# Two transformer blocks in split fp32: another order of matmuls in the projections, later inverse roots, another start and end

**Profile.** One profiled execution on the slowest core, in us unless ns is written; L12 is line 12 of the kernel. 1 busy time (PEld: TensorE's weight loads), 2 busy tenths in 40 slices (PEclk: granted clock), 3 DMA queues, 4 the chain that ended last, 5 costly groups with the idle time before them and its releaser, 6 DMA issues.

```text
span 1062.4 us, 18504 instructions
## 1 busy us (share of the span) xinstructions
PE 1050.5 (99%) x7128; PEld 960.9 (90%) x7128; DVE 769.4 (72%) x945; ACT 580.5 (55%) x810; POOL 184.0 (17%) x209
## 2 busy tenths in 40 slices
PE   9999999999999999999999999999999999999997
PEld 8899999998888888899888888999999988888887
DVE  5799875648999996468777765666665687787552
ACT  5745799346656554367544454546566365444442
POOL 0300000222321220022322220010000223222200
PEclk9999999999999999999999999999999999999999
DMA  8744366645766757466766575654444466664751
GB/s 258 217 141 157 120 206 200 229 159 160 197 183 174 196 158 222 137 193 190 195 179 192 148 204 164 221 181 154 159 148 154 136 170 195 190 193 140 213 166 40
DMA packets 289747, 186.97 MB, mean 176 GB/s; under 512 B 6703, under 2 KB 286326, under 8 KB 289686
## 3 DMA queue, kind: packets, MB, share of 16 engines
q1 hardware_dynamic: 289566, 186.02, 59.7%
q10 hardware_dynamic: 120, 0.09, 0.0%
HBM read 184.94 MB, written 1.08 MB: 175 GB/s over the span
## 4 chain that ended last, share of the span: by engine, by line
PE 92%; DVE 3%; ACT 2%; DMA 1%; SPq 1%; issue 0%; ACTq 0%; DVEq 0%
PE psum L1794 36%; PE psum L1831 20%; PE psum L1795 18%; PE psum L1787 4%; PE psum L1789 4%; PE psum L1788 4%; DVE wl L1213 1%; PE psum L1890 1%; PE psum L1857 1%; PE psum L1891 1%; PE psum L1892 1%; ACT wh L567 1%; PE psum L2077 1%; DMA raw<-in_w_in 1%; PE psum L2105 1%; ACT parts L601 1%
## 5 line engine op out<-in xcount | busy, mean ns | idle before, releaser
L1794 PE MATMUL psum<-parts,wh 128*128 128x512 f32 x1628 | 576.9, 399 | 0.0
L1213 DVE TENSOR_TENSOR wl<-raw,wh 128x2048 fp32r<-128x2048 f32 (+3 forms) x210 | 415.3, 1995 | 107.6 <-ACT wh L567 107.4
L1795 PE MATMUL psum<-parts,wl 128*128 128x256 f32 x1628 | 457.2, 281 | 0.0
L1794 PEld LDWEIGHTS psum<-parts,wh 128*128 128x128 f32 x1628 | 306.0, 188 | 76.3 <-DVE wl L1213 0.5
L567 ACT ACTIVATE wh<-raw 128x2048 fp32r<-128x2048 f32 (+3 forms) x211 | 330.0, 1584 | 47.2 <-PE psum L1789 36.1
L1795 PEld LDWEIGHTS psum<-parts,wl 128*128 128x128 f32 x1628 | 307.6, 189 | 0.1
L1831 PE MATMUL psum<-parts,wh 128*128 128x256 f32 x1376 | 252.3, 285 | 0.2 <-DVE wl L1213 0.2
L1831 PEld LDWEIGHTS psum<-parts,wh 128*128 128x128 f32 x1376 | 214.7, 192 | 3.1 <-issue 2.0
L1831 PE MATMUL psum<-parts,wl 128*128 128x256 f32 x688 | 194.3, 283 | 0.0
L924 ACT ACTIVATE page_q<-psum 128x512 f32<-128x512 f32 x68 | 40.6, 597 | 167.4 <-PE psum L1795 167.4
L1831 PEld LDWEIGHTS psum<-parts,wl 128*128 128x128 f32 x688 | 131.9, 192 | 0.0
(11 more groups left out here) (244 smaller groups left out, 947.2 us busy)
## 6 DMA issues: line engine op xcount, KB each, us to landing
raw<-in_ffn_w_in SPq DMA_DIRECT2D x88, 512.0 KB
raw<-in_w_in SPq DMA_DIRECT2D x24, 1024.0 KB
raw<-in_w_up SPq DMA_DIRECT2D x48, 512.0 KB
raw<-in_w_mix_in SPq DMA_DIRECT2D x20, 1024.0 KB
raw<-in_ffn_w_out SPq DMA_DIRECT2D x32, 448.0 KB
raw<-in_w_down SPq DMA_DIRECT2D x24, 512.0 KB
raw<-in_ffn_w_out SPq DMA_DIRECT2D x16, 512.0 KB
raw<-in_w_attn_br SPq DMA_DIRECT2D x4, 1024.0 KB
```

What stands on the lines that cost most here:

```text
L1213: dve.tensor_tensor(place(wl, u), place(raw, u), place(wh, u).bitcast(F32), ALU.subtract).then_inc(rest, 1)
L1794: mm(ps, w, both.rearrange("p h t -> p (h t)"), start=first, stop=False)
L1795: return mm(ps[:, 0:T], wl[:, slot, w0:w0 + P], both[:, 0, :], start=False, stop=last)
```

**Old kernel.**

| | before |
|---|---|
| device time, median of 3 | 1060.05 us (1059.98 to 1060.81) |
| the profiled execution: time / span | 1064.18 us / 1062.4 us |
| TensorE busy | 1050.5 us (99%), 7128 matmuls |
| VectorE / ScalarE / GpSimd busy | 769.4 / 580.5 / 184.0 us |
| the chain that ended last | TensorE 92%, VectorE 3%, ScalarE 2% |
| 512-column matmuls of the projections, L1794 | 1628, mean 399 ns |
| 256-column matmuls beside them, L1795 | 1628, mean 281 ns |

**Reference program.**

```python
xn = _rmsnorm(x, ffn_norm)                       # block 1
up = xn @ w_up                                   # 1024 -> 2 * 3072
g = _causal_dwconv(up[..., :3072], ffn_conv_w, ffn_conv_b)
x = x + (gelu(g) * up[..., 3072:]) @ w_down      # 3072 -> 1024
...
x = x + 0.5 * (silu(gate) * up) @ ffn1_w_out     # block 2: gate, up = rms_norm(x) @ ffn1_w_in, 2 * 2816
...                                              # two attentions, gates, w_o
x = x + 0.5 * (silu(gate) * up) @ ffn2_w_out
return rms_norm(x, final_norm)
```

**Change tried.** The matmuls of both output halves are put together: 512 columns for half 0, 512 for half 1, then the two of 256. In the down projection two neighbouring blocks of the contraction are put together in the same way, in one bank. `spread_inv` is issued inside the second unit, and `key_spread` between the halves of unit 6. The first weight unit is rounded after four of eight activation tiles, and TensorE takes two passes of unit 1 ahead of the last pass of unit 0. Four filler matmuls instead of two run at the start, as soon as `ones` is set; later ones are reduced. At the end each tile is scaled by its gain as it is completed, and the four output tiles are shared between ScalarE and VectorE.

```diff
-        fin_banks = [banks[1], banks[3], banks[5], banks[0]]
+        fin_banks = [banks[1], banks[3], banks[5], banks[4]]
@@ SyncE, stores
-                    sp.wait_ge(fin_copied, 2 * h + i + 1)
+                    sp.wait_ge((fin_copied, fin_copied_d)[i], h + 1)
@@ ScalarE, start
-            gained_high(0, 8)
+            gained_high(0, 4)
             round_unit(0)
+            gained_high(4, 4)
@@ ScalarE, end
-            for f in range(4):
-                act.wait_ge(fin_turned, f + 1)
-                h, i = f // 2, f % 2
-                act.activation(xtok[:, i, h * 512:(h + 1) * 512], fin_banks[f][:, :], ACT.Copy, scale=rms[:, i:i + 1]).then_inc(fin_copied, 1)
+            for h in range(2):
+                act.wait_ge(fin_turned, 2 * h + 1)
+                act.activation(xtok[:, 0, h * 512:(h + 1) * 512], fin_banks[2 * h][:, :], ACT.Copy, scale=rms[:, 0:1]).then_inc(fin_copied, 1)
@@ GpSimd, start
+            pool.memset(ones[:, :], 1.0).then_inc(consts, 1)
             pool.memset(ident[:, :], 0.0).then_inc(pool_seq, 1)
-            pool.memset(ones[:, :], 1.0).then_inc(consts, 1)
@@ VectorE
+            norm_diag(0)
             rest_half(1, 1, rest, rounded, 2)
-            norm_diag(0)
+            def final_tile(k):
+                dve.wait_ge(read_d, READ_BY["D"][group(U["DN3"])] + k + 1)
+                dve.tensor_scalar(page_g[:, k, :], x[:, k, :], param("final_norm_2", k), None, ALU.mult).then_inc(xn_done, 1)
                     add(c)
+                    if name == "DN3":
+                        final_tile(c)
-            for k in range(K):
-                dve.wait_ge(read_d, READ_BY["D"][group(U["DN3"])] + k + 1)
-                dve.tensor_scalar(page_g[:, k, :], x[:, k, :], param("final_norm_2", k), None, ALU.mult).then_inc(xn_done, 1)
             dve.wait_ge(root_done, 7)
             dve.reciprocal(rms[:, :], rms[:, :]).then_inc(inv_done, 1)
+            dve.wait_ge(inv_done, 7)
+            for h in range(2):
+                dve.wait_ge(fin_turned, 2 * h + 2)
+                dve.tensor_scalar(xtok[:, 1, h * 512:(h + 1) * 512], fin_banks[2 * h + 1][:, :], rms[:, 1:2], None,
+                                  ALU.mult).then_inc(fin_copied_d, 1)
@@ TensorE
+            def both_halves(u, base, both, t0=0, ks=range(K), before=None):
+                for k in ks:
+                    if before:
+                        before(k)
+                    w = [k * 256 + s * P for s in range(2)]
+                    for s in range(2):
+                        mm(banks[base + s], wh[:, u % RING, w[s]:w[s] + P], both[:, t0 + k, :, :].rearrange("p h t -> p (h t)"),
+                           start=(k == 0), stop=False)
+                    for s in range(2):
+                        ins = mm(banks[base + s][:, 0:T], wl[:, u % RING, w[s]:w[s] + P], both[:, t0 + k, 0, :],
+                                 start=False, stop=(k == K - 1))
+                return ins
             def split_pair(u, base, i3=0, both=xx, t0=0):
                 unit_ready(u, i3)
-                split_half(u, 0, base, both, t0)
-                split_half(u, 1, base, both, t0).then_inc(mm_done, 1)
+                both_halves(u, base, both, t0).then_inc(mm_done, 1)
@@ up_first_two
-                split_pair(u + 1, RING_BASE[1], 0, both, t0)
+                both_halves(u + 1, RING_BASE[1], both, t0, range(2))
                 spread_inv(n)
+                both_halves(u + 1, RING_BASE[1], both, t0, range(2, K)).then_inc(mm_done, 1)
@@ start
-            keep_clock(2)
+            pe.wait_ge(consts, 1)
+            keep_clock(4)
+            pe.wait_ge(consts, CONSTS)
...
-                if e % 2:
-                    keep_clock(e)
+                if e == 1:
+                    keep_clock(1)
...
+            pe.wait_ge(early_round, 1)
+            half_pair(1, 0, (0, 1), **raw_parts)
             unit_ready(0)
...
@@ unit 6
-            key_spread()
             dots(4)
-            pair(6)
+            pair(6, between=key_spread)
@@ ffn_down
+                        for two in range(0, nk, 2) if c < 7 else ():
+                            ks = range(two, min(two + 2, nk))
+                            for k in ks:
+                                if c == 0 and r == 2:
+                                    pe.wait_ge(lo_done, lows + k0 + k + 1)
+                                mm(ps, wh[:, u % RING, w0 + k * P:w0 + k * P + P],
+                                   hidden[:, k0 + k, :, :].rearrange("p h t -> p (h t)"), start=(k0 + k == 0), stop=False)
+                            for k in ks:
+                                ins = mm(ps[:, 0:T], wl[:, u % RING, w0 + k * P:w0 + k * P + P], hidden[:, k0 + k, 0, :],
+                                         start=False, stop=(k0 + k == sum(pieces) - 1))
```

More of the change, by code:

```diff
@@ L333, in build @@
         lam_ready = sem("lam_ready")
-        fin_turned, fin_copied, stored = sem("fin_turned"), sem("fin_copied"), sem("stored")
+        fin_turned, fin_copied, fin_copied_d, stored = sem("fin_turned"), sem("fin_copied"), sem("fin_copied_d"), sem("stored")
         block = ctx.enter_context(nc.Block())
@@ L997, in _ @@
             norm_high(2)
+            round_unit(U["PR"] + 2)
             for m in range(2, 4):
                 evac(group(U["PR"]) + m, page_g[:, 2 * m:2 * m + 2, :])
-            round_unit(U["PR"] + 2)
             for m in range(4):
@@ L1822, in unit_ready, with half_pair @@
                 pe.wait_ge(rest, u + 1 + 3 * i3)
-            def half_pair(u, s, passes=(0, 1, 2), before=None, high=xh, low=xl, t0=0):
+            def half_pair(u, s, passes=(0, 1, 2), before=None, high=xh, low=xl, t0=0, final=2):
                 for k in range(K):
@@ L1831, in half_pair @@
                         ins = mm(bank(group(u))[:, s * T:(s + 1) * T], w, (low if j == 1 else high)[:, t0 + k, :],
-                                 start=(k == 0 and j == 0), stop=(k == K - 1 and j == passes[-1] and 1 in passes))
+                                 start=(k == 0 and j == 0), stop=(k == K - 1 and j == final))
                 return ins
@@ L1866, in first_pairs, with pair @@
                     split_half(v, 1, OUT_BASE[m], both, t0).then_inc(mm_done, 1)
-            def pair(u, i3=0, free=True, parts=(xh, xl, 0)):
+            def pair(u, i3=0, free=True, parts=(xh, xl, 0), between=None):
                 unit_ready(u, i3)
@@ L1875, in pair @@
                 half_pair(u, 0, **x_parts)
+                if between:
+                    between()
                 half_pair(u, 1, **x_parts).then_inc(mm_done, 1)
@@ L1922, in up_first_two, with input_ready @@
                 pe.wait_ge(signal, readers[before + (2 if n == 3 else 1)])
-                split_half(u, 0, RING_BASE[0], both, t0, lambda k: pe.wait_ge(ux_low, 8 * UNSCALED[n] + k + 1), range(6))
-                split_half(u, 1, RING_BASE[0], both, t0, ks=range(6))
-                split_half(u, 0, RING_BASE[0], both, t0, lambda k: pe.wait_ge(ux_low, 8 * UNSCALED[n] + k + 1), (6, 7))
+                def input_ready(k):
+                    pe.wait_ge(ux_low, 8 * UNSCALED[n] + k + 1)
+                both_halves(u, RING_BASE[0], both, t0, range(6), input_ready)
+                both_halves(u, RING_BASE[0], both, t0, (6,), input_ready)
+                split_half(u, 0, RING_BASE[0], both, t0, input_ready, (7,))
                 sum_added(n)
-                split_half(u, 1, RING_BASE[0], both, t0, ks=(6, 7)).then_inc(mm_done, 1)
+                split_half(u, 1, RING_BASE[0], both, t0, ks=(7,)).then_inc(mm_done, 1)
+                unit_ready(u + 1)
+                pe.wait_ge(signal, readers[before + (4 if n == 3 else 3)])
+                both_halves(u + 1, RING_BASE[1], both, t0, range(2))
                 spread_inv(n)
-                pe.wait_ge(signal, readers[before + (4 if n == 3 else 3)])
-                split_pair(u + 1, RING_BASE[1], 0, both, t0)
+                both_halves(u + 1, RING_BASE[1], both, t0, range(2, K)).then_inc(mm_done, 1)
             def first_normed(u, n):
@@ L1988, in keep_clock @@
                     mm(turn_bank[:, 0:T], wh[:, u % RING, 0:P], wh[:, u % RING, 0:T], start=True, stop=True)
-            pe.wait_ge(consts, CONSTS)
             def keep_clock(n):
@@ L2019, in _ @@
                 mm(bank(0)[0:72, 0:T], wh[:, 0, w[k]], hl[:, 16 + k, :], start=False, stop=False)
+            raw_parts = dict(zip(("high", "low", "t0"), unscaled(0)))
+            pe.wait_ge(early_round, 1)
+            half_pair(1, 0, (0, 1), **raw_parts)
             unit_ready(0)
@@ L2023, in _ @@
             ins.then_inc(mm_done, 1)
-            raw_parts = dict(zip(("high", "low", "t0"), unscaled(0)))
             pe.wait_ge(early_half, 1)
-            half_pair(1, 0, **raw_parts)
+            half_pair(1, 0, (2,), **raw_parts)
+            pe.wait_ge(rounded, 2)
+            spread_inv(0)
+            half_pair(1, 1, (0, 1), **raw_parts)
             unit_ready(1)
-            spread_inv(0)
```

(13 more changed lines are left out.)

**After the run.** New time over old: 0.9939, so faster.

| | before | after |
|---|---|---|
| device time, median (8 runs each) | 1060.43 us (1059.45 to 1063.02) | 1054.18 us (1052.38 to 1058.07) |
| the profiled execution: time / span | 1064.18 / 1062.4 us | 1053.47 / 1051.6 us |
| TensorE busy | 1050.5 us | 1041.9 us |
| matmuls on TensorE | 7128 | 7126 |

The ratio is 0.9939, with a 95% interval from 0.9923 to 0.9955: the changed kernel is faster by about 6.3 us (1060.43 - 1054.18), or 0.6%. The profiled execution of before took 3.75 us more than its median, so the two spans, 10.8 us apart, overstate the gain.

What follows compares the result with a forecast made beforehand. TensorE, busy for 99% of the span, was taken to bound the kernel. Order 1 + gaps 2.3 + end 2.6 + start 0.5 = 6.4 us off 1060.05 gave 1053.6 us, range 1046 to 1058.

Steps and rivals of the forecast that it cites:

- the order of the columns: Both projections: a second 512 put between a 512 and its 256, about 1,590 couples changed; 1 us off, several either way.
- two gaps on TensorE: TensorE's waits for the key diagonal (1.6 us) and inverse-root diagonal (1.4 us): 2.3 of 3.0 us counted as saved.
- the end: After the last add: tiles scaled earlier, about 1.5 us, and last scalings split between two engines, about 1.1 us; together 2.6 us.
- the start: Kernel start: first unit rounded sooner and filler matmuls dropped, partly offset by four fillers ahead of first transposes; 0.5 us.
- this gap: TensorE's three waits for the inverse-root diagonal, 1.4 us, with the product moved behind ready matmuls.
- The key gap: TensorE's 1.6 us wait for the key diagonal, to be closed by moving its product behind ready matmuls.
- The term for scaling tiles early: Kernel end: with seven tiles scaled earlier, the first transposes follow the last matmul; about 1.5 us saved.
- The term for sharing the last tiles between two engines: Kernel end: the last two ScalarE scalings, 1.16 us in sequence, split between two engines; about 1.1 us saved.
- The way to the other side: Two 256s in sequence expose the second weight load by 4 ns per couple, costing 6.4 us; time 1060 us.

**Why the prediction was right, and which terms were mis-sized.**

The forecast was 1053.6 us, from four terms: 1 us for the order of the columns, 2.3 us for two gaps on TensorE, 2.6 us for the end, 0.5 us for the start. The measured 1054.18 us lies 0.6 us from it, but the total held by luck, as terms off in opposite directions made up for each other: the change without the new order took 1052.95 us against 1061.22, 8.3 us less, where the other three terms make 5.4 us, and the order brought nothing on top.

**The main cause: the inverse root is spread later in the up projections.** (TensorE spreads the diagonal with the inverse roots over the partitions, now after the first couples of the second unit instead of ahead of them; a couple is one matmul of 512 columns and the one of 256 that goes with it.) Done alone in the kernel before, the late root gave 1055.47 us against 1061.29 us (ratio 0.9947, 0.9929 to 0.9965); undone alone in the changed kernel, it gave 1058.56 us where the changed kernel takes 1054.18. The step that failed was to price this gap at its waits, 1.4 us in three. The waits are the smaller part.

In the old order a projection goes on, after the entry where the root is spread, at one of two rates: 100 us of the third up projection held 568 matmuls in the profile of the kernel before and 579 with the late root alone, all at a granted clock of 1.00. Those are about 353 and 347 ns per couple from start to start, and 6 to 7 ns times about 530 couples make more than 3 us for an up projection with its down projection. The second pair shows it whole: from its third unit to its last couple it took 167.13 us before (504.84 to 671.97) and 163.97 us with the late root alone (503.13 to 667.10). With TensorE held up for the diagonal at the entry, the kernel before came out slow in all three projections of its profile and, with only its end edited, slow in two and fast in one; that the same code can go either way also fits its spread from 1055.66 to 1065.50 us. With the late root the three up projections started fast in both profiles of the old order that have it. The edit takes the wait away and puts the two matmuls that spread the root between couples, both at once; which of the two counts wasn't run apart, and why a restart picks one rate or the other stays open. In the changed kernel itself the late root saves something else: with the root put back its rate stays at 576 per 100 us, and the 4.4 us go with 2.1 us of waits and, in eight of twelve executions, a mean granted clock of 0.995 or 0.997, where seven of eight of the changed kernel had 0.998 or more.

The two profiles of before and after put the gain in the same place. The changed kernel is 0.95 us ahead at the sums of the first up projection (259.13 and 258.18 us), 9.39 us ahead at the last sums (1053.34 and 1043.95 us), and 10.8 us ahead at the end.

**The order of the columns** was put at 1 us, with several us either way. Alone it gave 1060.21 us against 1061.22 (ratio 0.9992, 0.9980 to 1.0005), so the small term came out about right, but the traces show a gain and a loss behind it, and the forecast had only one of the two. The traces of before and after, 1.41 and 1.39 us for four couples, had pointed to some 8 us for it; the late root alone gives 1.39 us in the old order too. The new order has a rate between the two, 576 per 100 us in the third up projection, and kept it after the waits in every profile that has it. Against that, the waits for the inverse root grew from 1.4 to 2.1 us with the order alone, and a wait can also cost clock: in that profile TensorE stood at a granted clock of 0.50 (1.2 GHz) from 870 to 872 us, right behind a 0.70 us wait for the inverse root. On top of the rest of the change the new order brings nothing that could be resolved: with everything but the order the kernel took 1052.95 us, with it 1054.18, and the intervals of the two ratios overlap.

**The key gap**, the wait for the key diagonal, was sized at its 1.6 us, of which most was counted. TensorE gained less, since the weights of a later unit weren't there. This is the timeline of the changed kernel at 65 us:

```profile
65.05 0.50 PE L1852 MATMUL psum<-parts,wh 128*128 128x256 f32 x2 [0.93 <-DVE wl L1213]
```

VectorE goes through its chain of top-64 steps there until it makes that rest from 62.71 us. A wait of 0.93 us that the kernel before didn't have took most of the gain. By the one-column sums of the two traces the changed kernel was 0.34 us ahead before the gap (41.03 and 40.69 us), 2.21 us ahead behind it (58.74 and 56.53 us) and 1.13 us ahead behind the new wait (72.03 and 70.90 us), so about 0.8 us stayed.

**The end** was put at 2.6 us. From the first of the last sums to the end of the span it took 9.06 us before (1053.34 to 1062.4) and 7.65 us after (1043.95 to 1051.6), so 1.4 us went. The term for scaling tiles early (1.5 us) was about right. The term for sharing the last tiles between two engines (1.1 us) was wrong: counted from the end of the last transposes, the scaling ended after 1.17 us (1046.65 to 1047.82) instead of 2.17 us (1057.43 to 1059.60), but the span ended no sooner for it: from the end of the last transposes to its end it took 4.97 us before and 4.95 us after. The four stores are issued on one queue, which took 2.06 us before and 1.82 us after and was done 0.36 us behind the last scaling before and 1.12 us behind it after, and from the end of the issue to the end of the span it took 2.4 us before (1059.96 to 1062.4) and 2.7 us after (1048.94 to 1051.6). That the queue is the limit is read from these rows; no run had the stores on two queues. With the end alone the kernel took 1059.60 us (ratio 0.9993, 0.9975 to 1.0011), too wide an interval to tell 1.4 from 2.6 us, but in its trace the same stretch takes 7.66 us (1049.84 to 1057.5), again 1.4 us less than before.

**The start** was put at 0.5 us, and the traces show 0.55 us: the transposes of the parameters begin at 25.50 us before and at 24.95 us after. At 41 us 0.34 us of it were left. Neither the start nor the key gap was run alone.

**The way to the other side**, a second 256 that exposes its weight load by 4 ns, didn't come: two 256s in sequence take 0.39 to 0.40 us where one takes 0.28, so the second starts 0.11 to 0.12 us after the first, like the 0.11 us from a 256 to the next 512 before.

**What to carry to other kernels.**

Give an engine that runs back to back something ready to do at the point where it would wait for a small result: what goes with the wait can cost several times its length. Here the edit that took away 1.4 us of waits brought 5.8 us. Before a rate that differs between two traces is put down to an edit, look for a kernel with the edit undone or done alone; here the same code showed both rates. When the last tiles of a kernel are made faster, look at the queue that issues their stores, as it may already be the limit.

**What the runs showed of the hardware.**

- Couples of a 512- and a 256-column matmul, each with its own weights, went at about 353 or 347 ns from start to start at the same granted clock of 1.00 (1.41 and 1.39 us for four). The Trainium skill, "TensorE: Matmul & The Clock Gate", section "Wait — 56ns, not 53.3ns?", gives columns over 2.4 GHz and about 2.5 ns per matmul for back-to-back matmuls. By that a couple would take an estimated 325 ns; both measured rates are slower, and the measurement decides.
- The slower rate can also set in later. With the late root alone, the first down projection waited 0.67 and 0.45 us for weights at 396.40 and 399.94 us; the stretch from 403 to 453 us then held 290 matmuls, like the 289 of the kernel before, though the up projection ahead of it had been fast (693 against 681 in 120 us). With everything but the order it was the same (waits of 0.36 and 1.38 us, then 291). In the new order a wait of 1.40 us at 395.93 us left the rate as it was: 299 matmuls in the same stretch of the changed kernel.

```profile
396.40 0.50 PE L1794 MATMUL psum<-parts,wh 128*128 128x512 f32 x1 [0.67 <-DVE wl L1213]
399.94 0.47 PE L1794 MATMUL psum<-parts,wh 128*128 128x512 f32 x1 [0.45 <-DVE wl L1213]
...
403.00:453.00 50.00, 50.00 (x290) 1.00 0.64 186
```

- In one profile TensorE fell from 2.4 to 1.2 GHz behind a stretch of one-column sums and a wait of 0.70 us: a granted clock of 0.50 from 870 to 872 us. In the profile with the root put back it stayed at 1.00 behind the same wait, and in the first profile it stayed at 1.00 behind the two earlier ones of 0.71 us, so such a wait doesn't always cost clock. The Trainium skill, same page, section "What's actually happening", says that the throttled state is the default and that activity releases it; the trace agrees as far as it goes, with 1.00 before the wait, 0.50 behind it, and 0.99 again from 872 us, after matmuls in close sequence.
